# Exact high and low halves of the indexer's operands, multiplied in two float32r passes

**Trace summary.** The page is one execution under the profiler, slowest core; times in us unless marked ns, Lnnn a source line. Parts: engine busy times, 40 slices in busy tenths (PEclk is TensorE's granted clock), DMA queues, the critical chain, the costliest instruction groups (busy, mean ns, idle before and its releaser), DMA issues. The chain is left out here.

```text
span 6533.6 us, 79784 instructions
## 1 busy us (share of the span) xinstructions
PE 5883.1 (90%) x25717; PEld 3491.1 (53%) x25717; DVE 3718.7 (57%) x10807; ACT 2857.3 (44%) x6063; POOL 92.3 (1%) x172
## 2 busy tenths in 40 slices
PE   5999999999899997678888999999999999987998
PEld 2444444444466765445555555566666666743444
DVE  1111111111265554888889898888888888363554
ACT  1222222222254544445555666666666665421332
POOL 0000000000000000000000000000000000000000
PEclk8999999999899999789999999999999999988999
DMA  3111111111500002111100000000000000123443
GB/s 131 43 45 55 43 45 55 43 45 50 151 30 28 33 28 83 36 42 32 34 17 7 12 7 12 7 7 12 7 7 7 7 3 5 53 101 107 153 154 115
DMA packets 215253, 301.97 MB, mean 46 GB/s; under 512 B 38115, under 2 KB 169891, under 8 KB 213731
## 3 DMA queue, kind: packets, MB, share of 16 engines
q1 hardware_dynamic: 202514, 256.85, 12.3%
q0 software_dynamic: 12368, 40.71, 1.6%
HBM read 189.98 MB, written 120.08 MB: 47 GB/s over the span
## 5 line engine op out<-in xcount | busy, mean ns | idle before, releaser
L453 PE MATMUL t_zp<-t_w,t_xT 128*128 128x512 f32 (+1 forms) x3696 | 1444.4, 551 | 42.5 <-DVE t_w L406 42.5
L1008 PE MATMUL p_SC<-p_ikT,p_iq 128*128 128x512 f32 (+3 forms) x2272 | 1103.2, 590 | 251.2 <-DVE p_mc L1152 248.8
L453 PEld LDWEIGHTS t_zp<-t_w,t_xT 128*128 128x128 f32 x3696 | 662.9, 192 | 779.2 <-issue 736.4
L1035 PEld LDWEIGHTS p_OP<-p_bv,p_PT 128*128 128x128 f32 x6336 | 870.2, 198 | 387.5 <-issue 343.3
L1084 ACT ACTIVATE p_relu<-p_SC 128x512 f32<-128x512 f32 (+3 forms) x1136 | 629.7, 564 | 612.9 <-PE p_SC L1008 513.2
L999 PE MATMUL p_SC<-p_bkT,p_bq 128*128 128x512 f32 (+3 forms) x1728 | 847.6, 573 | 20.9 <-DVE p_mc L1152 20.6
L1008 PEld LDWEIGHTS p_SC<-p_ikT,p_iq 128*128 128x128 f32 x2272 | 418.0, 196 | 817.4 <-DVE p_mc L1152 462.5
L1035 PE MATMUL p_OP<-p_bv,p_PT 128*128 128x64 f32 x6336 | 835.4, 275 | 9.8 <-ACT p_PT L1075 9.7
L288 ACT ACTIVATE t_z<-t_zp,t_rstd 128x512 f32<-128x512 f32 (+1 forms) x231 | 146.6, 635 | 1312.1 <-PE t_zp L453 1312.1
L1075 ACT ACTIVATE p_PT<-p_TP 128x512 f32<-128x512 f32 (+3 forms) x864 | 485.1, 562 | 483.0 <-PE p_TP L1025 481.7
L1220 DVE TENSOR_SCALAR_CACHE_REDUCE p_Y<-p_X,p_col 128x1024 bf16<-128x1024 f32 (+7 forms) x624 | 686.2, 1104 | 1.8 <-issue 0.3
(11 more groups left out here) (254 smaller groups left out, 5403.0 us busy)
## 6 DMA issues: line engine op xcount, KB each, us to landing
scr_qkT<-t_qT SPq DMA_DIRECT2D x33, 960.0 KB, 3.7
scr_part<-w_o POOLq DMA_DIRECT2D x96, 198.0 KB, 2.2
f_part<-scr_part SPq DMA_DIRECT2D x32, 594.0 KB, 4.7
t_x<-in_x_prompt SPq DMA_DIRECT2D x32, 512.0 KB, 3.8
f_gate<-scr_gate SPq DMA_DIRECT2D x32, 512.0 KB, 7.8
f_x<-in_x_prompt SPq DMA_DIRECT2D x32, 512.0 KB, 3.5
out_y_p<-f_y POOLq DMA_DIRECT2D x32, 512.0 KB, 6.8
p_iq<-scr_qkT SPq DMA_DIRECT2D x120, 128.0 KB, 2.8
```

What stands on the lines that cost most here:

```text
L453: mm = pe.matmul(zp[(NZ * p + c) % 2][:, 0:n], xT[:, p, k, :], w[:, k, a:a + n], start=(k == 0), stop=(k == KD - 1))
L1008: pe.matmul(bank(ring["I", t, k])[:, 0:w], iq[:, t % 2, h, :], ikT[:, 512 * c:512 * c + w], start=True, stop=True).then_inc(s_ready, 1)
L1035: mm = pe.matmul(OP[n % 2][:, 0:HD], PT[:, m % 2, b, :], bv[:, 4 * g + b, s * HD:(s + 1) * HD], start=(g == 0 and b == 0), stop=(last and ...
```

**Timings so far.**

| what | value |
|---|---|
| median of 3 runs | 6539.33 us |
| span of the profiled execution | 6533.6 us |
| PE busy | 5883.1 us (90%) |
| DVE busy | 3718.7 us (57%) |
| ACT busy | 2857.3 us (44%) |
| indexer products (L1008), PE | 2,272 passes, 1103.2 us busy |
| mean granted TensorE clock | 0.960 of full speed |

**Computes.**

```python
def _dsa_attend(q, qi, wi, pos_q, k, v, ki, topk):
    dots = jnp.einsum('nthd,nsd->ntsh', qi.astype(f32), ki.astype(f32)) * IDX_DIM ** -0.5
    score = jnp.einsum('ntsh,nth->nts', jax.nn.relu(dots), wi.astype(f32)) * IDX_HEADS ** -0.5
    admissible = jnp.arange(L)[None, :] <= pos_q[:, None]
    score = jnp.where(admissible[None], score, -jnp.inf)
    _, sel = lax.top_k(score, topk)
    ...
```

**Modification.** The first stage also writes, for each tile, the indexer's queries and key as a high part (a copy into float32r) and a low part (the rest, by a subtraction), stores them to a DRAM tensor of their own, and does this on VectorE between the turned group and its usual copy. The indexer loads the queries' halves, each one repeated on both groups of 64 rows, and the key as high half above low half. Each item is then two float32r matmuls that accumulate in one bank: low queries against both halves of the key, high queries against both. The relu no longer halves. The table that breaks ties is bf16 in place of fp32, with other values.

```diff
@@ -182,6 +185,7 @@
         cs = sb("cs", [P, 2, 2 * ROT])
         packed = sb("packed", [P, 2, 7, P])
         qT = sb("qT", [P, 2, TW])
+        halves = sb("halves", [P, 2, XW], F32R)
         xp = [ctx.enter_context(nc.psum_tensor(f"t_xp{i}", [P, 4, P], F32)) for i in range(2)]
         zp = [ctx.enter_context(nc.psum_tensor(f"t_zp{i}", [P, 512], F32)) for i in range(2)]
         tp = [ctx.enter_context(nc.psum_tensor(f"t_tp{i}", [P, 4, P], F32)) for i in range(2)]
@@ -230,6 +235,8 @@
                     sp.dma_start(dst, zz[:, c:c + n]).then_inc(z_stored[p], 16)
                 sp.wait_ge(qT_ready, 4 * (2 * u + p + 1))
                 sp.dma_start(scr["qkT"][bass.ts(t, P), :], qT[:, p, :]).then_inc(qT_stored[p], 16)
+                sp.wait_ge(halves_out, 2 * (2 * u + p + 1))
+                sp.dma_start(scr["halves"][bass.ts(t, P), :], halves[:, p, :].bitcast(F32)).then_inc(qT_stored[p], 16)
                 sp.wait_ge(gated, 2 * u + p + 1)
                 for dst, c, n in ((0, AG, 384), (384, BG, 384), (768, CG, 256)):
                     sp.dma_start(scr["gate"][at, dst:dst + n], z[:, p, c:c + n]).then_inc(z_stored[p], 16)
@@ -377,14 +384,26 @@
                 dve.tensor_scalar(z[:, p, IW:IW + 8], z[:, p, IW:IW + 8], IDX_SCALE, None, ALU.mult)\
                     .then_inc(roped, 1)
 
+            def split(u, p, src, i, high, low, low_src):
+
+                dve.tensor_copy(high, src).then_inc(high_out, 1)
+                dve.wait_ge(high_out, 2 * (2 * u + p) + i + 1)
+                same = high if i == 0 else high[HD:P, :]
+                dve.tensor_tensor(low, low_src, same, ALU.subtract).then_inc(halves_out, 1)
+
             def qT_out(u, p, start=False):
                 for i in range(4):
                     n = 4 if i < 3 else T_N - 12
                     dve.wait_ge(z_turned, 4 * (2 * u + p) + i + 1)
                     if i == 0 and not start:
-                        dve.wait_ge(qT_stored[p], 16 * u)
-                    dve.tensor_copy(qT[:, p, i * 512:i * 512 + n * P],
-                                    tp[i % 2][:, 0:n, :].rearrange("q a b -> q (a b)")).then_inc(qT_ready, 1)
+                        dve.wait_ge(qT_stored[p], 32 * u)
+                    turned = tp[i % 2][:, 0:n, :].rearrange("q a b -> q (a b)")
+                    if i == 0:
+                        split(u, p, turned, 0, halves[:, p, 0:4 * P], halves[:, p, 4 * P:8 * P], turned)
+                    if i == 3:
+                        both = halves[:, p, 8 * P:9 * P]
+                        split(u, p, turned[:, 2 * P:3 * P], 1, both, both[HD:P, :], turned[HD:P, 2 * P:3 * P])
+                    dve.tensor_copy(qT[:, p, i * 512:i * 512 + n * P], turned).then_inc(qT_ready, 1)
 
             def step(prev=None, prev_t=None, ahead=None, start=False, x_start=False):
                 if prev:
@@ -860,7 +879,7 @@
 
         ikT, bkT, bv = sb("ikT", [P, SEQ]), sb("bkT", [P, SEQ]), sb("bv", [P, NT, P])
         ident, causal = sb("ident", [P, P]), sb("causal", [P, P])
-        iq, iw = sb("iq", [P, 2, 8, P]), sb("iw", [P, 2, 8])
+        iq, iw = sb("iq", [P, 2, 2, 8, P]), sb("iw", [P, 2, 8])
         bq = sb("bq", [P, 2, HEADS, P])
         S = sb("S", [P, 3, SEQ])
         X = sb("X", [P, 2, SEQ])
@@ -870,7 +889,7 @@
         G = GT
         bias = sb("bias", [P, SEQ], BF16)
         rank = bias[:, :].bitcast(U16)
-        ties = sb("ties", [P, SEQ])
+        ties = sb("ties", [P, SEQ], BF16)
         relu = sb("relu", [P, 3, 1024])
         PT = sb("PT", [P, 2, 4, P])
         o = sb("o", [P, 2, HEADS * HD])
@@ -911,11 +931,12 @@
 
             def index_queries(t):
                 p = t % 2
-                for a in range(2):
-                    for s in range(2):
-                        sp.dma_start(iq[a * HD:(a + 1) * HD, p, s:8:2, :],
-                                     qkT[t * P + s * HD:t * P + (s + 1) * HD, T_IQ * P:T_AQ * P]
-                                     .rearrange("p (s c) -> p s c", c=P)).then_inc(iq_in[p], 16)
+                for part in range(2):
+                    for a in range(2):
+                        for s in range(2):
+                            sp.dma_start(iq[a * HD:(a + 1) * HD, p, part, s:8:2, :],
+                                         scr["halves"][t * P + s * HD:t * P + (s + 1) * HD, 4 * P * part:4 * P * (part + 1)]
+                                         .rearrange("p (s c) -> p s c", c=P)).then_inc(iq_in[p], 16)
                 sp.dma_start(iw[:, p, :], scr["iw"][t * P:(t + 1) * P, :]).then_inc(iq_in[p], 16)
 
             def queries(t):
@@ -927,9 +948,9 @@
 
             def keys(g):
                 rows = slice(1024 * g, 1024 * (g + 1))
-                for dst, slot in ((ikT, T_IK), (bkT, T_BK)):
+                for dst, src, slot in ((ikT, scr["halves"], 8), (bkT, qkT, T_BK)):
                     sp.dma_start(dst[:, rows].rearrange("p (t c) -> p t c", c=P),
-                                 qkT[rows, slot * P:(slot + 1) * P].rearrange("(t p) c -> p t c", p=P))\
+                                 src[rows, slot * P:(slot + 1) * P].rearrange("(t p) c -> p t c", p=P))\
                         .then_inc(keys_in[g], 16)
                 sp.dma_start(bv[:, 8 * g:8 * g + 8, :], outs["dsa_v"][rows, :].rearrange("(t p) c -> p t c", p=P))\
                     .then_inc(keys_in[g], 16)
@@ -1002,11 +1023,14 @@
             def index(t, k):
                 h, big, c = index_items(t)[k]
                 if k == 0:
-                    pe.wait_ge(iq_in[t % 2], 80 * (t // 2))
+                    pe.wait_ge(iq_in[t % 2], IQ_IN * (t // 2))
                     pe.wait_ge(keys_in[t // 8], KEYS_IN[t // 8])
                 w = width(t, c)
-                pe.matmul(bank(ring["I", t, k])[:, 0:w], iq[:, t % 2, h, :], ikT[:, 512 * c:512 * c + w],
-                          start=True, stop=True).then_inc(s_ready, 1)
+                to, keys = bank(ring["I", t, k])[:, 0:w], ikT[:, 512 * c:512 * c + w].bitcast(F32R)
+
+
+                pe.matmul(to, iq[:, t % 2, 1, h, :].bitcast(F32R), keys, start=True, stop=False)
+                pe.matmul(to, iq[:, t % 2, 0, h, :].bitcast(F32R), keys, start=False, stop=True).then_inc(s_ready, 1)
 
             def count_undone(t):
                 to = bank(ring["U", t])
@@ -1081,7 +1105,7 @@
                 if j >= 3:
                     act.wait_ge(idx_added, j - 2)
                 act.wait_ge(s_ready, r + 1)
-                act.activation(relu[:, j % 3, 512 * (c % 2):512 * (c % 2) + w], SC[r % 4][:, 0:w], ACT.Relu, scale=0.5)\
+                act.activation(relu[:, j % 3, 512 * (c % 2):512 * (c % 2) + w], SC[r % 4][:, 0:w], ACT.Relu)\
                     .then_inc(relu_done, 1)
 
             def statistic(t, i):
@@ -2111,7 +2135,7 @@
 
 
 SCRATCH = {"mem_kT": (P, 2 * MEM), "akv": (SEQ, 256), "iw": ((NT + 1) * P, 8), "gate": ((NT + 1) * P, D),
-           "qkT": ((NT + 1) * P, TW), "o": ((NT + 1) * P, D),
+           "qkT": ((NT + 1) * P, TW), "halves": ((NT + 1) * P, XW), "o": ((NT + 1) * P, D),
            "page_k": (NSEQ * PAST, P), "page_v": (NSEQ * PAST, P), "page_i": (NSEQ * PAST, HD),
            "part": (len(DILATIONS) * SEQ, PW)}
 
@@ -2149,8 +2173,10 @@
     slope = math.sqrt(2.0 * math.pi) * np.exp(0.5 * z * z) / seen
     search = np.stack([-z, z, -slope, slope, seen - AIM, np.full(SEQ, AIM)], axis=1)
     search = search.reshape(NT, P, 6).transpose(1, 0, 2).astype(f)
-    ties = (-TIE * np.arange(1, SEQ + 1)).astype(f)[None]
-    edge = -TIE * (SEQ + 1)
+    place = np.arange(SEQ)
+    ties = -TIE_EDGE * 2.0 ** (place // 128 - 32.0) * (1 + place % 128 / 128)
+    ties = (ties.astype(f).view(np.uint32) >> 16).astype(np.uint16)[None]
+    edge = -TIE_EDGE
     signs = np.tile(np.concatenate([[-1, 1, 1, -1, 3, 5, 0, 0], TOPK - np.arange(1, 9),
                                     [0, 0, -edge, edge]]), (P, 1)).astype(f)
     causal_s = np.where(np.arange(TDEC)[None, :] <= t, 0.0, NEG).astype(f)
```

More of the change, by code:

```diff
@@ L27 @@
 I32 = mybir.dt.int32
+F32R = mybir.dt.float32r
 ALU = mybir.AluOpType
@@ L60 @@
 TW = T_N * P
+XW = 9 * P
 ROT = 16
@@ L195, in project_tokens @@
             sem(n) for n in ("rope_step", "roped", "pairs_packed", "z_turned", "qT_ready"))
+        high_out, halves_out = sem("high_out"), sem("halves_out")
         gated = sem("gated")
@@ L262, in _ @@
             for p in range(2):
-                sp.wait_ge(qT_stored[p], 16 * (NLAST + 1 - p))
+                sp.wait_ge(qT_stored[p], 32 * (NLAST + 1 - p))
             sp.wait_ge(z_stored[0], 16 * (8 * NLAST + 9))
@@ L742 @@
 ZS, ZP, ZC, CN, CN_JUNK = 45, 49, 53, 61, 65
-TIE = 2.0 ** -110
+TIE_EDGE = 2.0 ** -90
 SLOW_STEPS = 22 + 3 * SLOW_ROUNDS
@@ L893, in attend_sparse @@
         KEYS_IN = (48, 48, 48, 80)
+        IQ_IN = 16 * 9
         iq_in = [sem(f"iq_in{p}") for p in range(2)]
@@ L952, in _ @@
             sp.dma_start(search[:, :, :], ins["search"]).then_inc(const_in, 16)
```

(4 more changed lines are left out.)

**Estimate beforehand.** The prediction took TensorE to bound the sparse stage, VectorE close behind and the bound after the change. From 6539 us it took 190 us saved there and added 43 us in the first stage: about 6390 us, range 6275 to 6490 us.

**After the run.** Slower: a run takes 8.4% more time than it did.

The changed kernel takes 7097.41 us (median of 4 runs, 7073.98 to 7119.42) against 6538.18 us before: a ratio of 1.0837, 95% interval 1.0789 to 1.0885. The forecast was 6390 us.

A forecast was written before the change was run, and what follows sets the result against it.

The forecast's parts named there:

- keeps all its work: Sparse stage: VectorE's work stays unchanged, so most of the 430 us less TensorE work can't be collected.
- The price of the product: Sparse stage: a float32r pass costs 0.21 us, half an fp32 pass, so an item falls from 0.86 to 0.43 us.
- the 430 us in the sum: Sparse stage: TensorE work saved, from 125 full chunks times 8 heads times 0.43 us.
- 57 us in place of 190: Sparse stage: the predicted gain was 190 us, from 128 us of VectorE waits and some 60 us of smaller gaps.
- VectorE becomes the bound: Sparse stage: with cheaper products VectorE sets the limit; its idle time is some 400 us over the stage's 2,900.
- all 128 us in which VectorE waited behind products: Sparse stage: VectorE's waits for the relu and the scores, 82 and 46 us, go away.
- 60 us more: Sparse stage: some 60 us of smaller gaps are also collected, beside the 128 us.
- 69 us in place of 43: First stage: the split's two VectorE passes before the copy add 1.29 us for each of 33 tiles, 43 us.
- the additional DMA traffic is hidden: Whole kernel: more DMA traffic from the change is hidden, with no time added for it.
- The rival of the prediction: Sparse stage: a float32r pass takes 0.43 us like fp32, only the 43 us remain, about 6582 us; no separate chance given.

**Why the prediction was wrong.**

The prediction was 6390 us, some 147 us less than before; the kernel took 559 us more. It had the new tie table in front of it in the diff and gave it no term.

**The main cause: the tie values send four of thirty tiles into the exhaustive search, 522 us.** The prediction took for granted that VectorE "keeps all its work". That is the step that failed. How much work VectorE has depends on data: for each tile it searches a threshold with eight counting passes over the scores, and a branch behind them decides whether an exhaustive search of 24 more passes over the whole tile follows. Before, no tile took it. With only the tie table of the change put into the old kernel, the time went from about 6537 to 7081 us. With tie values in equal steps, as before the change, put back into the changed kernel, it went from 7097 to 6554 us, and the sparse stage from 3542.9 to 3020.6 us. VectorE's busy time moves by 504 to 507 us in both.

The mechanism, as the code has it: keys whose eight relus are all zero score exactly zero, and only their tie values order them. In a row whose 256th best key lies among them, the search must find a threshold between two tie values. It keeps a lower and an upper bound and steps to where a straight line through their counts meets the target; for such a row the bounds soon are 0 and the "edge" below all ties. Linear ties suit a straight line. The new ones halve with every 128 keys towards the front, so that 4,096 different values fit into bf16, and the edge is -2^-90 for every tile. In the tile of 896 keys the largest tie is near 2^-115, so some 25 halvings of nothing lie between it and the edge, and by the code a straight line wins about one or two of them a step. With twelve counts all four tiles still fell back. With twenty only those of 3072 and 4096 keys did, the two that stepping through the code had named beforehand. That speaks strongly for this mechanism; no run counted the zeros in the rows, and none found the number of steps that the other two tiles need.

**The price of the product was right.** The prediction took half of an fp32 pass for a float32r pass, 0.21 us; where nothing holds TensorE up, their starts lie 0.22 to 0.23 us apart. But TensorE's busy time in the sparse stage fell by 271 us (from 2776.1 us before to 2505.3 in the changed kernel with linear ties), not by the 430 us in the sum. (The chunks come to 131 full widths rather than the 125 of the sum, and the saving to 0.41 us an item rather than 0.43, which gives the same 430.) Part of what is missing is the clock: its mean granted value in the stage was 0.96 before and is 0.92 with linear ties, and all other products pay for it. The products with the attention's keys, which nothing changed, went from 848 to 896 us of busy time, the turns from 509 to 530, and the products with the values from 835 to 862. That makes 96 of the 159 us; the others were not traced.

**What that is worth was put too high: the stage gave 57 us in place of 190.** That "VectorE becomes the bound" was right: dropping one of the two float32r passes changed the stage by 3 us, and with six counts in place of eight it was 249 us shorter for 253 us less work of VectorE. But the sum then took all 128 us in which VectorE waited behind products, and 60 us more. VectorE's idle time in the stage fell only from 485 to 434 us. Its waits for relu and scores went from 117 us to 72 over the same part of the stage. What TensorE saved went mostly into waiting: its waits for a score bank that VectorE had not yet emptied grew from 249 to 437 us. A likely reason, which no run isolates, is the ring of four score banks that both engines go through in a fixed order: a score can't be started before VectorE has emptied its bank, so VectorE waits for it again a little later, however short the product is. And VectorE was most of the bound before as well: with fp32 products, six counts in place of eight took 248 us of work from VectorE and 204 us from the stage. An idle share of 13% to 15% was no reserve of that size.

**The first stage cost 69 us in place of 43.** The sum had the two new VectorE passes ahead of the copy of the first turned group, 1.29 us more wait of TensorE for each tile. That wait grew much as foreseen, from 12.3 to 55.9 us in all (1.67 in place of 0.44 us a tile). The other 25 us had no term, and go with TensorE's clock: before, 20 of the 33 tiles came through the pauses around the turns at the full clock, and with the pause of 1.67 us none did, so that turns and the first products behind them ran at half of it. That is 20 more tiles at somewhat over 1 us each. With the split moved behind the copies, both parts are gone: the stage ended at 1701.7 us, against 1702.3 before. (In the traces, the granted clock was 0.50 in the 2 us behind such a pause, in which TensorE was busy throughout.) The Trainium skill, page "TensorE: Matmul & The Clock Gate", section "What's actually happening", describes just two clock states and has activity release the higher one. The trace agrees, with 0.50 behind the pause and 1.00 before it and some us later.

That the additional DMA traffic is hidden was right: the version with the split moved has the same stores, and its first stage is as short as before.

**The rival of the prediction** (a float32r pass as slow as an fp32 pass, 6582 us) was not what happened; the loss came from a side that it didn't look at.

So the outcome is 539 us between the two profiled executions, by stages: 69 in the first, 465 in the sparse one (522 for the exhaustive search, 57 back from the products), 2 before it and 2 behind it. Without the exhaustive search the forecast would still have missed: the changed kernel with linear ties took 6554 us, 0.3% more than before.

**What to carry to other kernels.**

Look for branches that depend on data before taking an engine's work as given. When a change touches constants that a search or a test works on, ask how many steps it now needs; a fallback that never ran is in no row of the profile before. And a table that has to shrink for space can keep its shape: 16-bit integers with a scale elsewhere kept these ties linear, in the same bytes as bf16.

Here two engines were busy for 90% and 84% of a stage and shared a ring of buffers, and halving the largest product of one gave a fraction of the other's idle time, 57 of 485 us. Count on such a fraction, not on the whole. New work on results that another engine is waiting to overwrite belongs behind their release: the same split cost 69 to 71 us ahead of the copies and nothing behind them.

**What the hardware showed beside that.**

Some executions of nearly every kernel here end about 35 us later than its others, with nothing different in their code. In the profiled ones the difference begins right behind the sparse stage. The first 100 us there, of an execution of the kernel before, and then of the version with the split moved, one of the later kind (7 runs gave 6477.98 to 6482.02 us and once 6517.82):

```profile
5684.00:5784.00 100.00, 72.01 (x285) 32.73 (x286) 54.38 (x151) 17.67 (x54) 3.22 (x5) 0.85 0.48 166
```

```profile
5635.00:5735.00 100.00, 82.38 (x196) 33.05 (x195) 22.10 (x50) 11.46 (x30) 3.22 (x5) 0.54 0.47 161
```

The granted clock is 0.85 in one and 0.54 in the other, at nearly the same DMA share, and TensorE needs 82 us for fewer instructions. The kernel before with the split alone took 6642.51 to 6652.35 us in all four runs, and in the profiled one the part behind the sparse stage was 37.5 us longer than before. So the four seem to lie all in the later group, which makes up most of the 46 us that this version took beyond what was expected; whether the shift of the start has anything to do with it was not tried. What makes the clock differ there is open.

A copy of 128x512 fp32 into float32r took 0.42 us on VectorE from SBUF and 0.69 from PSUM, while the subtraction of two operands took 0.69 from either. The Trainium skill, page "VectorE: DVE Perf Modes", section "Why PSUM operands drop a tier", says that a PSUM operand holds fp32 at the base rate because the faster mode takes both read ports of SBUF. The 0.42 and 0.69 us agree with it.
